# Hybrid diffusion step: 13 instead of 9 of the 22 up units of a layer by seven block products, and the first two down units of a part interleaved

### What is the reference?

```python
def conv_ffn(h, p):
    u = h @ p['w_up']
    t = u.shape[1]
    pad = CONV_WIDTH // 2
    up = jnp.pad(u, ((0, 0), (pad, pad), (0, 0)))
    w = p['conv_w']
    u = up[:, 0:t] * w[0] + up[:, 1:t + 1] * w[1] + up[:, 2:t + 2] * w[2] + p['conv_b']
    a, gt = u[..., :D_FF], u[..., D_FF:]
    return (a * jax.nn.silu(gt)) @ p['w_down']

def trunk_layer(x, mod, p, lam_init, rope, ctx):
    ...
    h = rms_norm(x, p['norm_ffn']) * (1.0 + scale_f) + shift_f
    x = x + gate_f * conv_ffn(h, p)
    return x, own_ctx
```

### What does the change do?

`SEVEN` lists more up units: 3, 6 and 4 in the three parts in place of 2, 4 and 3. Where before a seven-product unit was followed by a plain one (or by a down unit), units 4, 5, 6 of the first part, 0, 1, 2 and 4, 5, 6 of the second, and 0, 1, 2 of the third now follow one another; unit 4 of the third part stands alone. Separately, the first two down units of each part (d, then u) are done in the order d block 0, u block 0, d block 1, u block 1; so that both can be open at once, u accumulates in pair 3 of PSUM and no longer in pair 2, and d is read out after the third of the four blocks.

```diff
-SEVEN = [(4, 6), (0, 2, 4, 6), (0, 2, 4)]
+SEVEN = [(4, 5, 6), (0, 1, 2, 4, 5, 6), (0, 1, 2, 4)]
...
-                units.append(dict(kind="down", seven=False, part=part, f0=f0, nf=nf, a=a, s=a % 2, blocks=blocks))
+                units.append(dict(kind="down", seven=False, part=part, f0=f0, nf=nf, a=a, s=a % 2, pair=3 if a == 1 else a % 2 * 2, blocks=blocks))
...
-        ring = [(u, i) for u in units[1:] for i in range(len(u["blocks"]))]
+        turns = []
+        for u in units[1:]:
+            if u["kind"] == "down" and u["a"] == 1:
+                d = units[u["k"] - 1]
+                turns[-1] = [(d, 0), (u, 0), (d, 1), (u, 1)]
+            else:
+                turns.append([(u, i) for i in range(len(u["blocks"]))])
+        ring = [x for turn in turns for x in turn]
...
-            pair = 2 * u["s"] + row
+            pair = u["pair"] if u["kind"] == "down" else 2 * u["s"] + row
...
-        for k, u in enumerate(units[1:], 1):
-            old = units[k - 1]
-            final = ends and k == len(units) - 1
+        old = u0
+
+        def read_out(u):
+            plan.append(down_out(u)[0])
+            read_at[u["pair"]] = tally("fm_read")
+
+        for turn in turns:
+            u = turn[0][0]
+            final = ends and u is units[-1]
...
-            elif old["seven"] or k == 1:
+            elif old["seven"] or old is u0:
                 conv(old, G)
                 conv(old, A)
                 silu(old)
             else:
                 conv(old, A)
-            for i in range(len(u["blocks"])):
+            for i in range(len(turn)):
                 product()
...
+                elif u is not turn[-1][0] and i == 2:
+                    read_out(u)
+                    plan.append(down_out(u)[1])
+            old = turn[-1][0]
```

More of the change, by code:

```diff
@@ L752, in down_out @@
         def down_out(u):
-            return [dict(step=x, l=l, s=u["s"], a=u["a"], squares=u["part"] == len(FPARTS) - 1 and not ends,
+            return [dict(step=x, l=l, s=u["s"], pair=u["pair"], a=u["a"], squares=u["part"] == len(FPARTS) - 1 and not ends,
                          **(dict(halved=True) if ends and u["part"] == len(FPARTS) - 1 and u["a"] == KD - 1 else {})) for x in ("down_out", "down_out2")]
@@ L781, in ffn_products @@
             if old["kind"] == "down":
-                plan.append(down_out(old)[0])
-                read_at[2 * old["s"]] = tally("fm_read")
-            elif old["seven"] or k == 1:
+                read_out(old)
+            elif old["seven"] or old is u0:
                 conv(old, G)
@@ L2739, in down_out @@
                             dve.wait_ge(S[made], n(made))
-                            ins = dve.scalar_tensor_tensor(out=xT[:, f, a:b], in0=run(2 * s["s"], a, b), scalar=mod[:, s["l"], f + 5 * KD, int(a > 0):int(a > 0) + 1],
+                            ins = dve.scalar_tensor_tensor(out=xT[:, f, a:b], in0=run(s["pair"], a, b), scalar=mod[:, s["l"], f + 5 * KD, int(a > 0):int(a > 0) + 1],
                                                            in1=xT[:, f, a:b], op0=ALU.mult, op1=ALU.add)
@@ L2746, in down_out @@
                     dve.wait_ge(S["mod_ready"], n("mod_ready"))
-                    residual(n.turn * 2 + s["a"], 2 * s["s"], 5 * KD, s["l"])
+                    residual(n.turn * 2 + s["a"], s["pair"], 5 * KD, s["l"])
                 def fsplit(s):
```

### What does the profiler show before the change?

One profiled execution on the slowest core, in us unless ns is written; L12 is line 12 of the kernel. 1 busy time (PEld: TensorE's weight loads), 2 busy tenths in 40 slices (PEclk: granted clock), 3 DMA queues, 4 the chain that ended last, 5 costly groups with the idle time before them and its releaser, 6 DMA issues.

```text
span 2492.8 us, 41837 instructions
## 1 busy us (share of the span) xinstructions
PE 2412.2 (97%) x16727; PEld 2192.9 (88%) x16727; DVE 1534.6 (62%) x2732; ACT 1046.4 (42%) x1920; POOL 496.6 (20%) x418
## 2 busy tenths in 40 slices
PE   8999999999999999999999999999999999999999
PEld 6878977797799999999977799778878999999998
DVE  4675377636755865746657743775476568567373
ACT  5454255424534533424344533553344255234242
POOL 0500022022010322413104001221310104033040
PEclk9999999999999999999999999999999999999999
DMA  8212233331132223222332022321310422232222
GB/s 266 82 35 68 75 119 104 110 92 44 35 113 75 69 67 85 77 82 79 93 102 77 18 82 62 113 85 61 97 35 18 137 67 68 78 92 61 76 81 81
DMA packets 254658, 203.30 MB, mean 82 GB/s; under 512 B 10385, under 2 KB 237699, under 8 KB 254467
## 3 DMA queue, kind: packets, MB, share of 16 engines
q1 hardware_dynamic: 247362, 197.68, 26.3%
q10 hardware_dynamic: 7104, 2.95, 0.4%
HBM read 196.51 MB, written 4.10 MB: 80 GB/s over the span
## 4 chain that ended last, share of the span: by engine, by line
PE 89%; DVE 5%; ACT 3%; issue 2%; DMA 1%; POOL 0%; SPq 0%; ACTq 0%; DVEq 0%; POOLq 0%
PE ps L1804 25%; PE ps L1698 16%; PE ps L1828 8%; PE ps L1720 8%; PE ps L1915 6%; PE ps L1929 4%; PE ps L1683 3%; PE ps L1685 3%; PE ps L1684 3%; PE ps L1963 3%; PE ps L1555 1%; PE ps L1854 1%; ACT prob L2217 1%; PE ps L1953 1%; PE ps L1871 1%
## 5 line engine op out<-in xcount | busy, mean ns | idle before, releaser
L2752 DVE TENSOR_TENSOR wlo<-raw,whi 128x512 fp32r<-128x512 f32 (+1 forms) x246 | 202.2, 824 | 217.7 <-ACT whi L2283 217.7
L2283 ACT ACTIVATE whi<-raw 128x512 fp32r<-128x512 f32 (+1 forms) x246 | 151.0, 615 | 308.6 <-PE ps L1804 217.4
L2499 DVE TENSOR_TENSOR wlo<-raw,whi 128x1024 fp32r<-128x1024 f32 (+2 forms) x136 | 169.0, 1243 | 171.7 <-ACT whi L2084 170.7
L2855 POOL TENSOR_TENSOR rstd<-smean,mhalf 128x4 f32<-128x4 f32 (+3 forms) x96 | 114.0, 1191 | 520.8 <-DVE smean L2560 520.0
L2084 ACT ACTIVATE whi<-raw 128x1024 fp32r<-128x1024 f32 (+2 forms) x136 | 139.2, 1023 | 179.7 <-PE ps L1698 116.4
L2588 DVE TENSOR_REDUCE negmax<-ps 128x1 f32<-128x640 f32 x192 | 151.1, 820 | 61.7 <-PE ps L1915 60.6
L2217 ACT ACTIVATE prob<-ps,negmax 128x640 f32<-128x640 f32 x192 | 150.5, 791 | 68.2 <-DVE negmax L2588 68.2
L1720 PE MATMUL ps<-hhi,whi 128*128 128x320 f32 x512 | 176.3, 344 | 1.5 <-issue 1.5
L1804 PE MATMUL ps<-hlo,whi 128*128 128x320 f32 x768 | 175.0, 309 | 0.0
L1804 PE MATMUL ps<-hhi,whi 128*128 128x320 f32 x768 | 175.0, 309 | 0.0
L1804 PE MATMUL ps<-hhi,wlo 128*128 128x320 f32 x768 | 174.9, 309 | 0.0
(11 more groups left out here) (320 smaller groups left out, 6201.1 us busy)
## 6 DMA issues: line engine op xcount, KB each, us to landing
raw<-in_w_up SPq DMA_DIRECT2D x88, 512.0 KB, 5.0
raw<-in_w_in SPq DMA_DIRECT2D x40, 1024.0 KB, 5.3
raw<-in_w_ada SPq DMA_DIRECT2D x29, 1024.0 KB, 5.4
raw<-in_w_down SPq DMA_DIRECT2D x32, 512.0 KB, 3.7
adaw<-in_w_ada SPq DMA_DIRECT2D x8, 1024.0 KB, 11.9
raw<-in_w_o SPq DMA_DIRECT2D x8, 1024.0 KB, 5.0
raw<-in_w_down SPq DMA_DIRECT2D x16, 384.0 KB, 3.3
raw<-in_w_branch_a SPq DMA_DIRECT2D x4, 1024.0 KB, 6.3
```

Source lines behind the costliest of these rows:

```text
L2499: dve.tensor_tensor(dst(wlo), src, dst(whi).bitcast(F32), ALU.subtract).then_inc(S["lo_ready"], 1)
L2752: dve.tensor_tensor(ring_of(wlo, s["ring"], w), block_source(s), ring_of(whi, s["ring"], w).bitcast(F32), ALU.subtract)\
```

### How fast was the old version?

| | before |
|---|---|
| median time, us | 2493.87 (2492.82 to 2495.32) |
| profiled execution, us | 2494.61 |
| its span, us | 2492.8 |
| PE busy | 2412.2 us, 97% |
| PEld busy | 2192.9 us, 88% |
| DVE busy | 1534.6 us, 62% |
| ACT busy | 1046.4 us, 42% |
| POOL busy | 496.6 us, 20% |
| granted TensorE clock, mean | 0.996 |
| chain that ended last | PE 89%, DVE 5%, ACT 3%, issue 2% |

### Did it help?

The edit cost 1.1% of the run time.

The change made the kernel slower: 2522.44 us median (2521.41 to 2523.90) against 2494.05 us before, ratio 1.0114 (95% interval 1.0101 to 1.0126), +28.4 us. The profiled execution's span is 2520.0 us against 2492.8, with a mean granted clock of 0.995.

A forecast was written before the change was run, and what follows sets the result against it. TensorE was taken to bound the MLP: 14.1 us of matmuls and 9.0 us of waits saved (23.1), against some 38 us of new waits, gave +15, about 2508 us, range 2474 to 2526, chance of slower 0.65.

The forecast's parts named there:

- The saving of matmuls: In the eight units that change over, four a layer: each frees 1.76 us of TensorE, 14.1 us in all.
- The down units' six waits for `alo`: In the down units: all six waits go, 9.0 us, as the second down unit's block gives TensorE about 3 us work.
- The loop: Seven-product units behind another: convolution, `up_fin`, GpSimd's sums and splits wait on one another, about 14.5 to 16 us long.
- the rival that VectorE is simply out of time: Follow-up forecasts, following units: VectorE's work keeps them near 15 us or more without the sums, 2510 us or more; no chance.
- The size of the new waits: TensorE in the 16 units directly behind a seven-product unit: 2 to 3 us of new waits each, some 38 us.
- The lead of four blocks: In the units behind a seven-product unit: takes up part of the lag, leaving 2 to 3 us of waits each.
- The break-even of 1.44 us: New TensorE wait in each of the 16 following units at which the change would be neither faster nor slower.
- the stated way to the other side: Following units: the lead hides most lag, waits about 0.5 us a unit, 8 us, giving 2479 us; chance of faster 0.27.

### Why was the prediction right in direction and too small in size?

The main cause is a closed chain of waits that outlasts TensorE's work in every seven-product unit that follows another (a following unit). The convolution of unit k lets GpSimd do `up_fin` of k (1.95 and 2.14 us), GpSimd's weight sums for the next unit come only behind that (1.69 and 1.30 us for the first two), ScalarE and VectorE split them, and behind these splits, in the order of the plan, stand the last combinations and the convolution of the next unit. Once round is 16.5 us where TensorE needs 12.32. With the sums of the following units left out, and the same instructions on TensorE, ScalarE and VectorE, the kernel took 2488.5 us in place of 2522.4, and the 16 units were too long by 20.6 us in all in place of 54.8. With one sum of 1.3 us made twice, the last unit of seven of the eight runs of three became 1.3 to 1.4 us longer.

TensorE meets the late convolution at its fourth product, which waits until ScalarE has copied the first (`wp1`, tile `wu`); that copy stands in ScalarE's order behind the silu of the unit before, and the silu waits for VectorE's convolution. These 12 waits are 22.7 us. In the third unit of a run (start and length in us, the wait before in brackets):

```profile
1003.89 0.74 ACT L2324 ACTIVATE vg<-vg 128x640 f32<-128x640 f32 x1 [1.67 <-DVE vg L2808]
1004.54 0.42 ACT L2304 ACTIVATE wu<-ps 128x320 f32<-128x320 f32 x1
1005.10 0.38 PE L1844 MATMUL ps<-hhi,whi 128*128 128x320 f32 x1 [2.07 <-ACT wu L2304]
```

- **The saving of matmuls, 14.1 us: right.** Each of the eight units has 84 matmuls in place of 96, 12.32 us in place of 14.08 where nothing holds it up.
- **The down units' six waits for `alo` (the low part of the activations that they multiply), 9.0 us: right, and a little small.** The interleaving alone gave 2481.1 us, 12.9 less than before. 12.1 of it lie in the down stretches: the 9.0 of waits, about 1.5 of gaps beside them, and 1.5 from a stretch of half clock that followed one of the waits.
- **The loop: right as a mechanism.** It was forecast at 14.5 to 16 us, a little short of the measured 16.5; beside VectorE's work two of its steps on GpSimd took 2.14 and 1.69 us, where the rows that it was worked out from have 1.61 and 1.30. That VectorE has its full work in a unit of 13.6 us without the sums, and that leaving out GpSimd's sums alone gave back 34 us, rules out the rival that VectorE is simply out of time at 16.5 us. It also bounds that rival: 1.29 us of the 3.43 for each following unit stay without the sums, with VectorE busy for 12.68 us of a unit. It does not separate the order of waits from the longer splits beside the sums, up to about 1 us of each unit.
- **The size of the new waits, 2 to 3 us for each of 16 units, 38 us: this is the step that failed.** It measured 54.8 us, 3.4 a unit. The lead of four blocks was counted as relief in every unit. It is spent once in a run of three: where the first unit was on time (12.32 us) the second was too long by only 1.3 us and the third by 4.2, the full difference between 16.5 and 12.32. That is 2.7 us a unit, as forecast, and holds in four of the eight runs of three. The other four began late (first unit 0.1 to 1.3 us too long), and there both followers paid, 4.2 and 4.2 or 5.3 and 2.8, 4.1 us a unit. Two of the late runs stand in the first parts, whose first seven-product unit took 13.6 us before the change too; the other two stand one plain unit behind a run of three, and the units that begin them were 12.32 us before the change and with the interleaving alone. So one plain unit does not give the lead back, even where the run's first unit is on time: with the list alone one such unit took 12.32 us, and the unit behind it was still 4.65 us too long.
- **The clock was in no term of the sum, and cost little in these units.** 49 of their matmuls ran at half clock, with starts 0.267 us apart in place of 0.147, which would be 5.9 us (49 x 0.12) if TensorE set the pace. It does not: the third units of the four runs that began on time took 16.53 and 16.52 us with 12 such matmuls and 16.53 and 16.49 without.
- **The sum.** -14.1, -12.1, +54.8 and +1.1 give +29.7, against +27.2 by the profiled spans and +28.4 by the medians. With 54.8 in place of 38 the forecast of 2508 us would have been 2525. The break-even of 1.44 us for each following unit was passed by more than twice on average, though four of the 16 stayed at 1.3; the stated way to the other side, 0.5 us a unit, did not occur in any of the 16.
- The order of the two pieces of GpSimd's work is not itself the fault. With the sums ahead of `up_fin` the kernel took 2579.8 us, since ScalarE then stood 8.0 us before its own step of `up_fin` with its splits behind it; with that step moved later too, 2530.7 us. In each of the three orders GpSimd's sums and `up_fin` stayed in series with the convolutions.

The Trainium skill's page "SBUF — State Buffer", section "Who interferes with whom", says that a VectorE instruction with two SBUF inputs contends with a GpSimd instruction that reads SBUF, that the order of issue decides which of them is blocked, and that a VectorE instruction with at most one SBUF input, outside its two-port modes, does not contend. The traces agree: the split from SBUF took 0.68 us alone or when it started ahead of `va` on GpSimd, and 1.66 us when it started while `va` ran, while the combination, which has one input in PSUM, took 0.48 us beside it, as elsewhere.

### What carries over to other kernels?

An optimisation that removes work from the bounding engine adds work to the helpers; before it is applied to neighbouring units, follow one result through all helpers to the same point of the next unit, with each engine's program order counted as a dependency, and compare once round (here 16.5 us) with the bounding engine's time (12.32). A look-ahead hides a slow loop only once, so a run pays the full difference from its second or third unit on, and here one easier unit between two runs did not win the lead back. Time two independent parts of a change alone: here one gained 12.9 us and the other lost 41.6, which add up to the 28.4 of both within 0.3.

### What did the runs show of the hardware?

TensorE lost its clock after waits of about 2 us. In the second unit of the worst run (the stretch, its length, the busy us and instructions of PE, PEld, DVE, ACT and POOL, then the granted clock, DMA share and GB/s):

```profile
1039.76:1048.00 8.24, 6.19 (x41) 5.66 (x39) 6.80 (x12) 4.51 (x8) 3.63 (x3) 1.00 0.13 35
1048.00:1052.00 4.00, 3.87 (x16) 3.90 (x17) 4.00 (x7) 2.66 (x5) 2.22 (x2) 0.58 0.00 0
1052.00:1057.39 5.39, 4.53 (x31) 4.29 (x30) 3.96 (x4) 0.84 (x3) 5.31 (x4) 0.99 0.45 128
```

PE's timeline of the same unit, after its longest wait and once the clock had fallen (start, length, operation):

```profile
1048.13 0.38 PE L1844 MATMUL ps<-hhi,whi 128*128 128x320 f32 x1 [2.06 <-ACT wu L2304]
...
1049.14 0.47 PE L1844 MATMUL ps<-hhi,wlo 128*128 128x320 f32 x1
1049.40 0.47 PE L1844 MATMUL ps<-hhi,whi 128*128 128x320 f32 x1
```

In the 8.24 us before, TensorE had been busy for 6.19; then it started matmuls every 0.26 to 0.27 us, the lower of its two levels (1.2 in place of 2.4 GHz), until 1052. Busy time hides this: the matmuls are longer, so PE looks busy while it does half the work. Other units with waits of the same length kept the full clock (the third unit at 996.75, 1.00), so such waits may or may not cost it.

Beside those at its start and end, which every run here has, the kernel before had two such stretches, both outside its up units and the first among the down units:

```profile
1217.10:1220.50 3.40, 3.40 (x15) 3.40 (x14) 1.50 (x4) 0.79 (x2) 0.00 (x0) 0.50 0.02 6
1264.90:1271.70 6.80, 5.66 (x13) 4.46 (x14) 3.94 (x7) 4.60 (x9) 0.00 (x0) 0.50 0.48 154
```

The first came right behind a single wait for `alo`; ahead of that wait TensorE had worked without a gap:

```profile
1216.50 0.56 PE L1804 MATMUL ps<-ahi,whi 128*128 128x320 f32 x2 [1.96 <-DVE alo L2804]
```

The same wait in the second layer (1.97 us, at 2446.49) did not cost the clock; with the new list alone, where these waits were back, both did.

What half clock costs depends on who sets the pace. Among the down units TensorE does: that stretch was 3.75 us longer than without the wait, its counterpart in the second layer, with the same wait and the full clock, 2.23, so 1.5 us went to 13 matmuls of 0.12 us more. In the following units of the change the loop of waits does, and the longer matmuls filled time in which TensorE would have waited. So too with the sums ahead of `up_fin`, where the waits reach 7.3 us and some 165 matmuls of the up units ran at that pace: third units with 1 to 10 of them took 13.64 to 13.70 us, and the one without 13.61. With the following units' sums left out there were none in the up units.

The kernel with the interleaving alone had neither stretch in its profiled execution. The wait ahead of the first is gone with the interleaving. That the second is missing fits the 1.7 us that its span gained beyond its down stretches, but was not tested by itself.
